# Other start addresses in SBUF for the activation tiles, constants and small tables of a two-block transformer kernel

## The edit

`CG`, `MODS` and `AB` (928, 576 and 160 bytes a partition) and 32 unused bytes stood ahead of `XTH`; they now stand behind `C`. `SM` grows from 992 to 1024 bytes, so that `MT` and all that follow it keep their addresses. `HTH` and `HTL` start 384 bytes lower, at `r0`. `POS` and `MGF` are placed from `xt0` and go down with `XTH`. No instruction, wait or transfer differs otherwise.

| tile | start before, bytes from the base | after |
|---|---|---|
| XTH | 73728 + 1696 (32 modulo 64) | 73728 (0 modulo 64) |
| XTL, C | 32 modulo 64 | 0 modulo 64 |
| CG | 0 modulo 64 | 0 modulo 64 |
| MODS, AB | 32 modulo 64 | 32 modulo 64 |
| SM | 32 modulo 64 | 32 modulo 64 |
| HTH | 120832 (0 modulo 2048) | 120448 (0 modulo 128, 1664 modulo 2048) |
| HTL | 143360 (0 modulo 2048) | 142976 (0 modulo 128) |
| XUH, XUL, HCH, HCL | 32 modulo 64 | the same |
| raw/wl, wh, X | 0 modulo 4096 | the same |

```diff
         X = fixed("X", [P, 2, D])
-        CG = fixed("CG", [P, NV])
-        MODS = fixed("MODS", [P, 72, 2])
-        AB = fixed("AB", [P, 40])
-        fixed.o += 32
         xt0 = fixed.o
         XTH = fixed("XTH", [P, 8, T], F32R)
         XTL = fixed("XTL", [P, 8, T], F32R)
         C = fixed("C", [P, CK])
-        SM = fixed("SM", [P, 248])
+        CG = fixed("CG", [P, NV])
+        SM = fixed("SM", [P, 256])
+        MODS = fixed("MODS", [P, 72, 2])
+        AB = fixed("AB", [P, 40])
         MT = [fixed(f"MT{i}", [P, 512]) for i in range(2)]
         FT = [fixed(f"FT{i}", [P, 512]) for i in range(2)]
         at0 = fixed.o
@@
         r0 = fixed.o
         r1 = r0 + 46 * 1024 + 32
 
-        f_ = Region(r0 + 384, r1)
+        f_ = Region(r0, r1)
         HTH = f_("HTH", [P, NF, T], F32R)
         HTL = f_("HTL", [P, NF, T], F32R)
```

## The computation

```python
def swiglu(h, w_gate_up, w_down):
    gate, up = jnp.split(h @ w_gate_up, 2, axis=-1)
    return (jax.nn.silu(gate) * up) @ w_down

def ffn_sublayer(h, shift, scale, gate, g, w_in, w_out):
    hn = modulate(rmsnorm(h, g), shift, scale)
    a, b = jnp.split(hn @ w_in, 2, axis=-1)
    y = (jax.nn.silu(a) * b) @ w_out
    return h + 0.5 * gate[:, None, :] * y
```

## The kernel as it stood

| | |
|---|---|
| time, median of 3 | 1651.64 us (1649.8 to 1652.22) |
| profiled execution: time, span | 1652.22 us, 1650.4 us |
| PE busy | 1614.3 us (98%), 10737 matmuls |
| PE weight load busy | 1442.6 us (87%) |
| DVE, ACT, POOL busy | 980.3 us (59%), 827.2 us (50%), 148.6 us (9%) |
| HBM traffic | 187 GB/s over the span |

### Its profile

How to read it: one execution, slowest core, us unless ns; L and a number is a source line. 1 busy time by engine, 2 the same in 40 slices (tenths; PEclk the granted TensorE clock), 3 DMA queues, 4 the chain that set the end, 5 groups by cost and what they waited for, 6 DMA issues and landing times.

```text
span 1650.4 us, 25510 instructions
## 1 busy us (share of the span) xinstructions
PE 1614.3 (98%) x10737; PEld 1442.6 (87%) x10737; DVE 980.3 (59%) x1652; ACT 827.2 (50%) x1188; POOL 148.6 (9%) x141
## 2 busy tenths in 40 slices
PE   7999999999999999999999999999999999999997
PEld 6888899987879989998899999889888888789986
DVE  5686744445635575446665666567747876564444
ACT  4565543434569754444454464444545546354442
POOL 1210010100002200101001100001000000001000
PEclk9999999999999999999999999999999999999999
DMA  9756866777653355556555676598572565575552
GB/s 322 245 198 224 268 225 225 242 251 244 217 195 103 123 188 187 180 179 217 191 171 171 195 147 186 179 190 166 138 152 70 133 168 175 180 236 183 184 167 88
DMA packets 224417, 309.46 MB, mean 188 GB/s; under 512 B 5004, under 2 KB 146720, under 8 KB 224304
## 3 DMA queue, kind: packets, MB, share of 16 engines
q1 hardware_dynamic: 222064, 301.29, 60.1%
q0 software_dynamic: 1664, 5.84, 1.0%
q10 hardware_dynamic: 576, 0.71, 0.1%
HBM read 306.77 MB, written 1.05 MB: 187 GB/s over the span
## 4 chain that ended last, share of the span: by engine, by line
PE 88%; DVE 6%; ACT 4%; issue 1%; DMA 0%; POOL 0%; DVEq 0%; ACTq 0%
PE ps L144 85%; PE ps L147 2%; DVE wl L157 2%; DVE SM L167 1%; DVE MT L167 1%; ACT wh L153 1%; ACT L153 1%; ACT SA L153 1%; DVE X L167 0%; ACT FT L153 0%; DVE MT L164 0%; DMA X<-in_x_dram 0%; ACT MT L153 0%; DVE SM L163 0%; DVE SA L167 0%
## 5 line engine op out<-in xcount | busy, mean ns | idle before, releaser
L157 DVE TENSOR_TENSOR wl<-raw,wh 128x1024 fp32r<-128x1024 f32 x498 | 606.6, 1258 | 407.1 <-ACT wh L153 406.3
L153 ACT ACTIVATE wh<-raw 128x1024 fp32r<-128x1024 f32 x498 | 502.0, 1053 | 231.1 <-PE ps L144 105.2
L144 PE MATMUL ps<-XTH,wh 128*128 128x256 f32 x1792 | 512.1, 286 | 4.9 <-issue 3.6
L144 PE MATMUL ps<-XTH,wl 128*128 128x256 f32 x1792 | 504.3, 281 | 0.6 <-DVE wl L157 0.6
L144 PE MATMUL ps<-XTL,wh 128*128 128x256 f32 x1792 | 504.2, 281 | 0.0
L144 PEld LDWEIGHTS ps<-XTH,wh 128*128 128x128 f32 x1792 | 339.6, 190 | 17.4 <-issue 8.8
L144 PEld LDWEIGHTS ps<-XTL,wh 128*128 128x128 f32 x1792 | 339.5, 189 | 2.8 <-issue 2.4
L144 PEld LDWEIGHTS ps<-XTH,wl 128*128 128x128 f32 x1792 | 339.4, 189 | 0.8 <-DVE wl L157 0.8
L144 PE MATMUL ps<-wh,XTH 128*128 128x512 f32 x352 | 143.3, 407 | 0.0
L144 PE MATMUL ps<-wl,XTH 128*128 128x512 f32 x352 | 139.0, 395 | 0.0
L144 PE MATMUL ps<-wh,XTL 128*128 128x512 f32 x352 | 139.0, 395 | 0.0
(11 more groups left out here) (295 smaller groups left out, 1972.1 us busy)
## 6 DMA issues: line engine op xcount, KB each, us to landing
raw<-in_w_ffn_in_dram SPq DMA_DIRECT2D x66, 1024.0 KB, 5.1
raw<-in_ffn_w_gate_up_dram SPq DMA_DIRECT2D x44, 1024.0 KB, 5.1
raw<-in_w_in_dram SPq DMA_DIRECT2D x40, 1024.0 KB, 8.5
raw<-in_w_ada_dram SPq DMA_DIRECT2D x36, 1024.0 KB, 5.8
raw<-in_w_ffn_out_dram SPq DMA_DIRECT2D x30, 1024.0 KB, 5.1
raw<-in_ffn_w_down_dram SPq DMA_DIRECT2D x20, 1024.0 KB, 5.1
raw<-in_a_w_qkv_dram SPq DMA_DIRECT2D x12, 1024.0 KB, 7.4
raw<-in_kv_w_dram SPq DMA_DIRECT2D x8, 1024.0 KB, 5.8
```

The costliest lines, as they stand in the source:

```text
L144: return NOTHING if self.e is None else self.e.matmul(o, l, r, start=start, stop=stop, skip_group_check=skip)
L153: return self.e.activation(o, i, fn, bias=bias, scale=scale)
L157: return NOTHING if self.e is None else self.e.tensor_tensor(o, a, b, f)
```

## On the chip

New time over old: 1.0051, so slower.

The kernel became slower: 1660.08 us (median of 4) against 1650.72 us (median of 4), a ratio of 1.0051 with a 95% interval of 1.0039 to 1.0063, +9.4 us. The profiled execution took 1659.65 us; its span is 1657.8 us, 7.4 us above that of before.

A forecast was written before the change was run, and what follows sets the result against it. The prediction took TensorE, busy 98% of the span, to bound the kernel. Gains of 5.8 and 18.3 us, less about 10% for waits, made 22 us off 1651.6: 1630 us, range 1606 to 1649, with 0.76 for faster.

The forecast's parts named there:

- What bounds the kernel: Whole kernel: TensorE, busy 98% of the span, bounds it; one matmul's start-to-start step decides, transfers and other engines have slack.
- The gain of XTH as weights: Matmuls with XTH/XTL as weights, 512 moving columns: 5.5 ns less on 3 x 352 matmuls, 5.8 us saved; the firmer term.
- the odd 32 bytes: XTH/XTL start at 32 modulo 64 from the base; blamed for the 5.5 ns between 0.2327 and 0.2273 us steps.
- XTH as the moving operand: 5,376 matmuls of 256 columns: step from 0.117 to 0.1137 us, 3.4 ns each, 18.3 us saved; bounds 0 and 29.6.
- The strongest way to slower: HTH-as-weights matmuls need a multiple of 2048: 5.8 us lost, 1657 us, or near 1652 if XTH gains; slower overall: 0.09.

## Afterwards

### Why the prediction was wrong

**The cause.** The change made the kernel 9.4 us slower, 0.5%, since it altered the distance between the activation tiles and the tiles of large weights that TensorE reads with them; what counts is whether that distance is a multiple of 256 bytes. No wait, transfer or other engine took part: PE's busy time rose by 8.8 us, DVE's and ACT's stayed within 0.6 us, and the steps beside which no other engine and no transfer was at work changed alike (hidden layer as weights 226.7 to 232.6 ns, input as weights 233.1 to 227.5, input moving 118.7 to 120.0). Three terms make it up, from the starts of all matmuls in the two traces. The hidden layer (HTH/HTL, the loaded operand) left a multiple of 256 bytes, and its step went from 227.3 to 232.9 ns on 1,056 matmuls: +5.9 us. The input (XTH/XTL) came to a multiple of 256 (of 2048 even, and as the moving operand no other multiple of 256 was tried). As the loaded operand under 512 moving columns it gained, 234.4 to 228.7 ns on 1,056 matmuls: -6.3 us. As the moving operand of 256 columns it lost, 118.4 to 119.9 ns on 5,376 matmuls: +7.0 us. The first two nearly cancel; the third is most of the outcome. With HTH put back alone the kernel still took 3.4 us more than before; with HTH moved alone, 4.3 us more.

**What bounds the kernel: right.** The prediction said that TensorE's step from start to start decides and that the other engines have slack. So it was.

**The gain of XTH as weights: right in size.** Forecast 5.8 us off, measured 6.3. Its reason was half wrong. It was laid to the odd 32 bytes, a start that is no multiple of 64. With XTH at 1664 bytes modulo 2048, a multiple of 64 and of 128, the step was 233.8 ns, no better than 234.4 at the odd 32; at a multiple of 256 it was 228.7.

**XTH as the moving operand: the step that failed.** The prediction had no measurement of such a matmul with an aligned operand. It halved the aligned step of 512 columns to 113.7 ns and booked 18.3 us of gain, with bounds of 0 and 29.6 us that allowed no loss. The aligned step turned out at 119.9 ns, in the steady stretches at 120.0 exactly, above the 118.4 of before: 7.0 us lost. Taken with HTH, which the sum put at nothing and which lost 5.9, this turns the forecast gain into a loss. Halving was wrong because the aligned step is not proportional to the columns: from 120.0 ns at 256 columns to 226.6 at 512 (both in steady stretches) is 106.6 ns for 256 columns, 0.4164 ns each, which is one column per cycle at the granted clock (1.00, the level of 2.4 GHz); what remains is a fixed 13.4 ns. Off the multiples of 256 the fixed part is small and the part per column larger: from 117.8 (the mean with HTH moved alone) to 234.4 is 0.455 ns a column and 1.2 ns fixed; from the 118.4 of before it would be 2.4 ns fixed. The two lines cross between 256 and 512 columns, at about 12.2 / 0.039 = 313 columns (an estimate from these four steps), so the same placement helps the long matmuls and hurts the short ones. That the number of columns does this is a reading and not shown: each line rests on two points, and the two kinds also differ in role, with the activation moving at 256 columns and loaded at 512. The trap was visible ahead: halving the unaligned step gives 234.4 / 2 = 117.2 ns, close to the 117 that the trace of the kernel before showed for the short ones. So the unaligned step scaled by about half between the two kinds; that says nothing of whether the aligned one does.

The Trainium skill, TensorE: Matmul & The Clock Gate, "Back-to-back issue gap", gives the spacing of isolated matmuls as N / 2.4 + 2.5 ns, a fixed part that does not scale. By that formula the gaps would be 109.2 and 215.8 ns at 256 and 512 columns (an estimate from the page). The steps here, matmuls in a stream with a weight load for each, are longer, 120.0 and 226.6 ns with the distance a multiple of 256; the fixed part read from them is 13.4 ns.

**HTH: priced, but as the unlikely side.** The strongest way to slower was that HTH needs its old place, 5.8 us lost and an end at 1657 us, or near 1652 if XTH gains as weights. That term came true to 0.1 us (5.9), and XTH did gain; the loss of moving XTH was in neither branch. The period was named as 2048 bytes; with HTH at 1792 modulo 2048 its step was 227.3 ns, so a multiple of 256 is enough. The forecast instead laid the difference to the odd 32 bytes, under which HTH, still at a multiple of 64 and of 128, lost nothing. The trace of the kernel before could not carry this: it had one good place (0 modulo 2048) and one bad (1696), and these differ in the odd 32 bytes and in everything above them.

**Address or distance.** With every tile 32 bytes higher the time was that of before (ratio 0.9998, 0.9989 to 1.0008) and HTH kept 227.3 ns, though it then stood at an odd 32 bytes. With HTH 32 bytes up and the weight tiles left in place, it took 233.7 ns. So it is the distance to the tiles read with it. The Trainium skill, SBUF — State Buffer, "A bandwidth-pool intuition that's wrong (but worth ruling out)", lists for TensorE's moving operand a "2nd independent read port for LDWEIGHTS". The runs bear on this: the start of one operand relative to the other changes the step by 2.5%, from 227.3 to 232.9 ns, so the two reads are not independent in time in this kernel. Where they meet is not shown; that the matmul's step carries the difference, and not the engine's waits, is.

**What stays open.** With raw and wl left in place and all else 32 bytes higher, the matmuls whose own two operands kept their distance slowed too, by 4 ns each (to 232.6 and 231.0 ns), so something beyond the single pair takes part; neighbours acting on each other would fit. The step of moving XTH also drifts between runs with the same distances (118.42, 117.82, 117.81 ns), 3.2 us in all. The traces show where. With XTH in its old place this step holds one of several paces for a whole stretch, near 117.3, 118.7 or 120.0 ns. From 628 to 749 us the kernel before (first lines) kept 120.0 ns, and the kernel with HTH moved alone (second lines), its XTH in the same place, kept 117.3:

```profile
650.00 0.28 PE L144 MATMUL ps<-XTH,wh 128*128 128x256 f32 x1
...
652.40 0.28 PE L144 MATMUL ps<-XTH,wl 128*128 128x256 f32 x1
```

```profile
650.02 0.28 PE L144 MATMUL ps<-XTH,wl 128*128 128x256 f32 x1
...
652.37 0.28 PE L144 MATMUL ps<-XTL,wh 128*128 128x256 f32 x1
```

Twenty steps each: 0.1200 us in the first and 0.1175 us in the second. About 935 undisturbed steps in this stretch at 2.7 ns are 2.5 of the 3.2 us. With XTH at a multiple of 256 nearly every undisturbed stretch has the 120.0 ns. So a step of 120.0 ns does not by itself tell the distance, and what picks the pace is open. The drift can account for the sum of the three terms from the two profiles, 6.6 us, being short of the measured 9.4, for the profiled execution of before was the slowest of its four (1652.22 us against a median of 1650.72): taken from the other two profiles, whose sums over moving XTH are 648.0 and 649.2 us instead of 652.6, it would be 10 to 11 us.

### What to carry to other kernels

In a kernel that TensorE bounds as here (busy 98% of the span), the distance between the tile it loads and the tile it streams is worth a measurement; moving any tile moves all behind it, so compare the start-to-start steps of each kind of matmul before and after, with the kinds that did not move as control. A step read at one number of columns, and in one role of the operand, cannot be scaled to another: half of 227 ns forecast 113.7, and 119.9 was measured. Read a step over many stretches and more than one execution, since one profile's mean was off by 0.6 ns. Here the shortest steps came with the loaded activation of the 512-column products at a multiple of 256 bytes from the streamed weights, and with the streamed activation of the 256-column products off it, at 32 bytes: 1645.72 us in a single execution, against 1650.22.

### What the runs showed of the hardware beyond this

Moving XTH with the distance at a multiple of 256 bytes runs like clockwork, 10th and 90th percentile of the step 120 and 120 ns in the kernel after; off it the same percentiles were 116 and 121 ns (before). The same holds for HTH as weights: 226 and 228 ns before, 229 and 240 after. The busy time of the weight loads also told of it: the three groups of loads ahead of moving XTH and XTL averaged 189 to 190 ns before and 192 after, while those ahead of moving XUH stayed at 188. In the kernel after:

```profile
L144 PEld LDWEIGHTS ps<-XTH,wh 128*128 128x128 f32 x1792 | 344.1, 192 | 17.6 <-issue 8.8
...
L144 PEld LDWEIGHTS ps<-XUH,wh 128*128 128x128 f32 x416 | 78.3, 188 | 2.8 <-DVE XUL L157 1.0
```
